# Low parts of second weight units made by VectorE instead of GpSimd in both mixers

## The chip, the cores and the metric

One Trainium2 chip, one core. The program is one launch of a hand-written kernel with one instruction stream per engine: TensorE (PE), VectorE (DVE), ScalarE (ACT), GpSimd (POOL) and the DMA queue of SyncE (SP). The metric is the device time of a run in microseconds. The kernel before took 2203.5 us (median of 3 runs, 2201.97 to 2205.84).

## The reference

Two blocks are applied to one sequence of 256 tokens with 1024 features, all in float32. The first block has two layers; each is a token mixer and then a mixture of 32 experts. The second is an attention layer and a Fourier layer, each with a feed-forward part. The change lies in the two token mixers:

```python
proj = h @ w_in                       # 1024 -> 5152, split into q, k, v, gates, ...
o_f = gla_chunked(q, k, v, lg_f, True)
o_b = flip(gla_chunked(flip(q), flip(k), flip(v), flip(lg_b), False))
o_a = merge_heads(rms_norm(o_f + o_b, gla_norm_g)) * silu(g_g)
y_a = o_a @ w_a
...
o_b2 = diff_attention(dq, dk, dv, lam, rel_bias)
y_b = merge_heads(rms_norm(o_b2, subn_g) * (1.0 - lam_init)) @ w_b
merged = sigmoid(gate_a) * y_a + sigmoid(gate_b) * y_b
return merged @ w_o
```

## The kernel before

A float32 product is made of three rounded ones (`mm3`): both the weights and the activations are split into a high part, the value rounded to fp32r, and a low part, the value less the high part. TensorE sums low x high, high x low and high x high.

Weights come from memory in blocks of 1 MB (`load`, on SP's queue) into slots of `ring`. Each block is split into two *units*. `unit` notes a unit in the list `units` with the name of the engine (`by`) that makes its low part, and `place` holds its index. ScalarE writes the high part of a unit into one of four buffers `his` (`act_units`, L387, tile `HBr`), and VectorE or GpSimd overwrites the raw weights in the slot with the low part (`low_part`, L393, tile `ringr`). Each unit is then used by 24 matmuls of 128x256 (L410). Its `his` buffer is free for the high part of the unit four places later.

ScalarE and VectorE run in a fixed, written order. So `act_units(act, upto)` stands in it wherever ScalarE is to make high parts, and `dve_units(dve, upto)` where VectorE is to make those low parts that are its own; `ahead(name)` is the place of a unit plus four, or the end of its series. GpSimd's stream, `pool_program`, is a set of small loads and then simply all of its low parts in the order of `units`, each as soon as its high part is there.

A mixer has 28 blocks, so 56 units, in this order: qk (2 blocks), v (2), dq (2), dk (2), dv (2), gg (2), gate (8), branch a (2), branch b (2), o (4). In both mixers GpSimd makes all their low parts, but for the first block of layer 0, which is VectorE's. `pe_mixer`, `act_mixer` and `dve_mixer` write out the order of each engine. TensorE goes through the blocks in that order and has small pieces between them: one step of the `mods` product (a matrix-vector product for the modulation vectors of later layers, 8 matmuls), and the recurrent and attention pieces. VectorE evacuates each block from PSUM (for instance `dve_dproj`, L1015, `dve_dv`, L1041), updates the GLA states (`dve_states`, L1178 and L1182), copies the row of modulations (L734), masks the scores, normalizes (`dve_anorm`: reciprocal L762, products L1260 and L1262), adds the bias to the logits (L1310), takes their maximum (L1313, L1315), mixes the two softmaxes (`dve_mixed`, L1327 to L1333), gates the branch outputs (`dve_branch`, L1407 and L1410) and makes low halves of activations (`dve_half`, L1687). L628 evacuates the bias of layer 0's attention. Four PSUM banks (`bank`) are handed out in turn to all of this, so that a bank not evacuated holds up the matmul that is next in turn.

Of the kernel before, what the change touches and what calls it, by code (L numbers as in the profile page):

```python
# [224 lines left out]
def build(nc, A, out):  # L225
    CST_W = sum(w for _, w in CONST_COLS.values())
    with ExitStack() as ctx:
# [198 lines left out]
        def sp_fm(sp, name, W, a0, by):  # L426

            load(sp, name, by_rows(W[:, a0:a0 + 256]), 8, 256)
            for m in range(2):
                unit((*name, m), name, 8, 256, lambda v, m=m: v[:, :, m * 128:(m + 1) * 128], by)  # L430

        def sp_tm(sp, name, W, a0, by):

            load(sp, name, by_rows(W[:, a0:a0 + 256]), 8, 256)
            for m in range(2):
                unit((*name, m), name, 8, 256, lambda v, m=m: v[:, m * 4:(m + 1) * 4, :], by)
# [519 lines left out]
        def sp_mixer(sp, l):  # L956
            W = A["w_in"][l]

            def fm(what, g, a):
                sp_fm(sp, (what, l, g), W, a, "pool")  # L960

            def branch(which, w, g):
                name = ("branch", l, which, g)
                load(sp, name, by_rows(w[:, g * 512:(g + 1) * 512]), 4, 512)
                for m in range(2):
                    unit((*name, m), name, 4, 512, lambda v, m=m: v[:, :, m * 256:(m + 1) * 256], "pool")
# [9 lines left out]
            sp_tm(sp, ("v", l, 0), W, 512, "pool")  # L976
            if l == 0:
                sp_mods(sp, 1)
            sp_tm(sp, ("v", l, 1), W, 768, "pool")
# [9 lines left out]
            sp_tm(sp, ("dv", l, 0), W, 2592, "pool")  # L989
            sp_mods(sp, 2 if l == 0 else 1)  # L990
            sp_tm(sp, ("dv", l, 1), W, 2848, "pool")
# [12 lines left out]
            for g in range(4):  # L1004
                sp_fm(sp, ("o", l, g), A["w_out"][l], g * 256, "pool")
                sp_mods(sp, (1, 2, 3, 1)[g])
# [564 lines left out]
        def dve_mixer(dve, l, m):  # L1571
            M = mods[:, l * 48:(l + 1) * 48]
            lam_init = 0.8 - 0.6 * math.exp(-0.3 * l)
            dve.wait_ge(*pe_unit["qk", l, 0, 1])
            dve.op.tensor_scalar(m.qT, bank["qk", l, 0][:, :], 0.125, None, ALU.mult).then_inc(*dve_mix.inc("qk", l, 0))
            dve_mods(dve, l)
            dve_lr(dve, l, m)
            dve.wait_ge(*pe_unit["qk", l, 1, 1])
            dve.op.tensor_copy(m.kT, bank["qk", l, 1][:, :]).then_inc(*dve_mix.inc("qk", l, 1))
            dve_mods(dve, 1 - l)  # L1580
            dve_z(dve, l, m)
            dve_mods(dve, 1)
            for g in range(2):
                if g:
                    dve_decay(dve, l, m)
                dve.wait_ge(*pe_unit["v", l, g, 1])
                dve.op.tensor_copy(v3(m.vt, 2)[:, :, sl(g)], v3(bank["v", l, g][:, :], 2)).then_inc(*dve_mix.inc("v", l, g))
                dve_mods(dve, 1)
# [9 lines left out]
            dve_dproj(dve, l, m, 0, 0)  # L1598
            dve_mods(dve, 1)
# [4 lines left out]
            dve_dproj(dve, l, m, 0, 1)  # L1604
            dve_mods(dve, 1)
# [3 lines left out]
            dve_dproj(dve, l, m, 1, 0)  # L1609
            dve_mods(dve, 1)  # L1610
            dve_states(dve, l, m, 0)
            dve_dnorm(dve, l, m, 0, 0)
            dve_dproj(dve, l, m, 1, 1)
            dve_mods(dve, 1)
            dve_states(dve, l, m, 1)
            dve_dnorm(dve, l, m, 0, 1)
            dve_dv(dve, l, m, 0)
            dve_mods(dve, 1)
            dve_states(dve, l, m, 2)
            dve_dnorm(dve, l, m, 1, 0)  # L1620
            dve_dv(dve, l, m, 1)
            dve_mods(dve, 1)
            for n in range(4):
# [5 lines left out]
                if n < 2:  # L1629
                    dve_gg(dve, l, m, n)  # L1630
                if n == 3:
# [6 lines left out]
            for u in range(11):  # L1638
# [17 lines left out]
                if u >= 3 and u % 2 == 0:  # L1656
                    dve_values(dve, l, m, (u - 4) // 2)
            dve_branch(dve, l, m, "a", 3)
# [6 lines left out]
            for g in range(4):  # L1665
                dve_branch(dve, l, m, "b", g)
# [10 lines left out]
            for g in range(4):  # L1677
                dve.wait_ge(*pe_unit["o", l, g, 1])
# [1558 lines left out]
```

## Time and profile before

| | |
|---|---|
| median of three runs | 2203.5 us |
| span of the profiled execution | 2198.2 us |
| TensorE busy | 2101.3 us, 96% |
| VectorE busy | 986.7 us, 45% |
| ScalarE busy | 711.6 us, 32% |
| GpSimd busy | 285.1 us, 13% |
| first mixer | from about 53 to 317 us of the span |
| second mixer | from about 798 to 1064 us |
| mean granted TensorE clock | 0.989 of full |

The span is the time from the first to the last instruction of one profiled execution; a run's time has a few microseconds around it. The page's chain of work that ended last goes for 81% of the span through TensorE, 10% through DMA and 5% through VectorE. A busy TensorE is one whose matmuls follow each other; the ends of matmuls are modelled. Below, the idle time before an instruction is given in brackets with what ended it.

### The profile page before, as it was taken

Reading aid. Unit: us, or ns where it says so; the run is one execution under the profiler, and the core shown is the slowest. Engines: PE = TensorE matmul, PEld = TensorE weight load, DVE = VectorE, ACT = ScalarE, POOL = GpSimd, SP = SyncE. Lnnn points to the kernel's source line nnn. Section 1 sums busy time; section 2 is a strip of 40 time slices with the busy share of each in tenths; the row PEclk is TensorE's granted clock in tenths of the full one; section 3 lists DMA queues with packets and bytes.
Section 4 is the critical chain, followed back from the end, with each engine's and each line's share of the span. In section 5 each row is a group of like instructions: output and inputs, shape, how many; then the busy total and the mean of one; then the engine's idle time right before and its main releaser. Section 6 shows DMA issues by size and latency. Waiting matters only on the chain.

```text
span 2198.2 us, 30903 instructions
## 1 busy us (share of the span) xinstructions
PE 2101.3 (96%) x13133; PEld 1419.7 (65%) x13133; DVE 986.7 (45%) x1926; ACT 711.6 (32%) x1295; POOL 285.1 (13%) x145
## 2 busy tenths in 40 slices
PE   6999999999989989999999999899998999999999
PEld 3777784444434558877644444444764699978997
DVE  3465752222212237566322222221346587757776
ACT  3434431111101144454222111111213655566554
POOL 4554520000000035455000000000000000000000
PEclk8999999999999999999999999999999999999999
DMA  9965779999999997667799999999556285245550
GB/s 350 329 230 192 262 293 382 421 421 420 421 419 421 421 359 244 223 230 306 286 409 416 421 421 421 420 421 412 173 198 233 94 273 187 97 139 192 173 194 36
DMA packets 193594, 657.35 MB, mean 299 GB/s; under 512 B 12923, under 2 KB 116837, under 8 KB 131880
## 3 DMA queue, kind: packets, MB, share of 16 engines
q1 hardware_dynamic: 190784, 651.74, 76.4%
q8 instruction: 108, 1.77, 0.3%
q0 software_dynamic: 1184, 2.08, 0.3%
q10 hardware_dynamic: 1480, 1.45, 0.2%
q14 instruction: 38, 0.31, 0.0%
HBM read 654.17 MB, written 1.06 MB: 298 GB/s over the span
## 4 chain that ended last, share of the span: by engine, by line
PE 81%; DMA 10%; DVE 5%; ACT 2%; issue 1%; POOL 1%; SPq 0%; DVEq 0%; ACTq 0%; POOLq 0%
PE ps L410 79%; DMA ring<-in_w_expert_in 5%; DMA ring<-in_w_in 2%; DMA hT<-in_w_expert_in 1%; DMA HB<-in_w_expert_out 1%; DVE AR L762 1%; PE ps L2086 1%; DVE ARr L1687 0%; PE ps L2760 0%; PE ps L2582 0%; PE ps L1999 0%; POOL cols L522 0%; ACT HBr L387 0%; POOL wup L543 0%; DVE ringr L393 0%
## 5 line engine op out<-in xcount | busy, mean ns | idle before, releaser
L410 PE MATMUL ps<-ring,AR 128*64 128x512 f32 (+2 forms) x1952 | 531.3, 581 | 14.4 <-DMA ring<-in_w_expert_in 7.3
L410 PE MATMUL ps<-XLr,HBr 128*128 128x256 f32 x1280 | 371.7, 290 | 14.5 <-POOL ringr L393 5.0
L410 PE MATMUL ps<-hTr,ringr 128*128 128x256 f32 x1280 | 364.3, 285 | 0.0
L410 PE MATMUL ps<-hTr,HBr 128*128 128x256 f32 x1280 | 364.1, 284 | 0.0
L393 POOL TENSOR_TENSOR ringr<-ring,HBr 128x1024 fp32r<-128x1024 f32 x110 | 267.3, 2449 | 728.4 <-ACT HBr L387 728.2
L410 PEld LDWEIGHTS ps<-ring,AR 128*64 128x64 f32 (+1 forms) x1952 | 183.8, 142 | 271.1 <-issue 248.8
L410 PE MATMUL ps<-AR 128*128 128x128 f32 (+6 forms) x1928 | 327.8, 326 | 5.4 <-DVE AR L2030 2.8
L387 ACT ACTIVATE HBr<-ring 128x1024 fp32r<-128x1024 f32 x260 | 266.1, 1051 | 185.2 <-PE ps L410 161.4
L410 PEld LDWEIGHTS ps<-AR 128*128 128x128 f32 (+2 forms) x1928 | 218.8, 180 | 88.2 <-issue 66.7
L410 PEld LDWEIGHTS ps<-XLr,HBr 128*128 128x128 f32 x1280 | 247.7, 194 | 33.1 <-issue 18.0
L410 PEld LDWEIGHTS ps<-hTr,ringr 128*128 128x128 f32 x1280 | 247.9, 194 | 2.2 <-issue 1.2
L410 PEld LDWEIGHTS ps<-hTr,HBr 128*128 128x128 f32 x1280 | 247.6, 193 | 0.0
L393 DVE TENSOR_TENSOR ringr<-ring,HBr 128x1024 fp32r<-128x1024 f32 x150 | 179.2, 1223 | 76.6 <-ACT HBr L387 76.3
L2078 DVE SCALAR_TENSOR_TENSOR AR<-AR,ps 128x512 f32<-128x512 f32 x32 | 22.1, 690 | 374.5 <-ACT AR L2073 374.5
L410 PE MATMUL ps<-HB,AR 128*64 128x512 f32 x448 | 172.2, 593 | 0.5 <-DMA HB<-in_w_expert_out 0.5
L2073 ACT ACTIVATE AR<-ps 128x512 f32<-128x512 f32 x32 | 19.2, 599 | 436.7 <-PE ps L410 436.7
L2137 DVE SCALAR_TENSOR_TENSOR ARr<-ps,smal,ARr 128x512 fp32r<-128x512 f32 x64 | 45.2, 747 | 228.3 <-ACT ARr L2128 222.1
L410 PE MATMUL ps<-HBr,ARr 128*128 128x512 f32 x416 | 135.9, 395 | 0.0
L2128 ACT ACTIVATE ARr<-ps,smal 128x512 fp32r<-128x512 f32 x64 | 40.7, 685 | 207.6 <-PE ps L410 207.6
L410 PE MATMUL ps<-hT,AR 128*64 128x512 f32 x232 | 104.6, 593 | 1.2 <-DMA hT<-in_w_expert_in 1.2
L410 PE MATMUL ps<-XL,AR 128*64 128x512 f32 x232 | 104.7, 593 | 0.0
L410 PE MATMUL ps<-ring,crep 128*32 128x512 f32 x704 | 95.3, 621 | 4.9 <-DVE mods L724 4.3
(322 smaller groups left out, 2723.0 us busy)
## 6 DMA issues: line engine op xcount, KB each, us to landing
ring<-in_w_expert_in SPq DMA_DIRECT2D x151, 1024.0 KB, 20.2
ring<-in_w_expert_out SPq DMA_DIRECT2D x77, 1024.0 KB, 18.0
ring<-in_mod_w SPq DMA_DIRECT2D x48, 1024.0 KB, 6.7
ring<-in_ffn_w_up SPq DMA_DIRECT2D x44, 1024.0 KB, 5.2
ring<-in_w_in SPq DMA_DIRECT2D x40, 1024.0 KB, 5.8
ring<-in_w_ada SPq DMA_DIRECT2D x40, 1024.0 KB, 7.6
HB<-in_w_expert_in SPq DMA_DIRECT2D x33, 1024.0 KB, 21.6
HB<-in_w_expert_out SPq DMA_DIRECT2D x23, 1024.0 KB, 19.4
```

The source lines that it names most:

```text
L387: act.op.activation(hi, raw, ACT.Copy).then_inc(*act_hi.inc(*name))
L393: lane.op.tensor_tensor(lo, sel(chunk(of, k, w)), hi.bitcast(F32), ALU.subtract).then_inc(*count.inc(*name))
L410: return pe.op.matmul(out_, lhsT, rhs, start=start, stop=stop, **kw)
L762: dve.op.reciprocal(rs[:, 0:n], rs[:, 0:n]).then_inc(*dve_norm.inc(tag, "rstd"))
L2073: act.op.activation(m.th["th", l, p], bank["up", l, p, 0][:, :], ACT.Tanh, scale=0.5).then_inc(*act_moe.inc("th", l, p))
L2078: dve.op.scalar_tensor_tensor(t, t, 1.0, bank["up", l, p, 0][:, :], ALU.add, ALU.mult).then_inc(*dve_moe.inc("gated", l, p))
L2086: t = pe.op.transpose(bank["turn", l, p][:, k * 128:(k + 1) * 128], by_twos(m.th["th", l, p], k), ident)
L2128: act.op.activation(m.y["y", l, p][1][:, sl(half, 512)], bank["down", l, p, half][:, :], ACT.Copy, scale=m.gp["gp", l, p]).then_inc(*act_m ...
L2137: dve.op.scalar_tensor_tensor(yr[:, sl(2 + half, 512)], bank["down", l, p, half][:, :], m.gp["gp", l, p], yr[:, sl(half, 512)].bitcast(F32 ...
```

## The change

The blocks of the two mixers that had "pool" as the maker of their low parts, except the first block of layer 1, now have it for their first unit only; the second unit has "dve". In `dve_mixer` calls of a new helper `units_past` are put between VectorE's steps, so that it makes its low parts there. Twice in the score loop (n = 2 and 3) a wait for the gate block is put ahead of the call.

```diff
 def sp_fm(sp, name, W, a0, by):
-        unit((*name, m), name, 8, 256, lambda v, m=m: v[:, :, m * 128:(m + 1) * 128], by)
+        unit((*name, m), name, 8, 256, lambda v, m=m: v[:, :, m * 128:(m + 1) * 128], ("pool", "dve")[m] if by == "both" else by)
...
             def fm(what, g, a):
-                sp_fm(sp, (what, l, g), W, a, "pool")
+                sp_fm(sp, (what, l, g), W, a, "both")
...
         def dve_mixer(dve, l, m):
...
+            def units_past(*name):
+                dve_units(dve, min(ahead(name), place.get(name, 0) + 4))
+
+            if l == 1:
+                units_past("qk", l, 0, 0)
             dve.wait_ge(*pe_unit["qk", l, 0, 1])
             dve.op.tensor_scalar(m.qT, bank["qk", l, 0][:, :], 0.125, None, ALU.mult).then_inc(*dve_mix.inc("qk", l, 0))
+            units_past("qk", l, 0, 1)
...
             dve_dproj(dve, l, m, 0, 0)
+            units_past("dq", l, 0, 1)
             dve_mods(dve, 1)
...
             dve_dproj(dve, l, m, 1, 0)
+            units_past("dk", l, 0, 1)
             dve_mods(dve, 1)
             dve_states(dve, l, m, 0)
...
             dve_dv(dve, l, m, 0)
+            units_past("dv", l, 0, 1)
...
                 if n < 2:
                     dve_gg(dve, l, m, n)
+                    units_past("gg", l, n, 1)
+                else:
+                    dve.wait_ge(*pe_unit["gate", l, n - 2, 1])
+                    units_past("gate", l, n - 2, 1)
                 if n == 3:
                     dve_anorm(dve, l, m, 0)
...
                 if u < 6:
+                    units_past("gate", l, u + 2, 0)
                     dve_mods(dve, 1)
                 elif u < 9:
+                    units_past("branch", l, "a", (u - 6) // 2, u % 2)
                     dve_branch(dve, l, m, "a", u - 6)
...
             for g in range(4):
+                units_past("branch", l, "b", g // 2, g % 2)
                 dve_branch(dve, l, m, "b", g)
...
             for g in range(4):
+                units_past("o", l, g, 0)
                 dve.wait_ge(*pe_unit["o", l, g, 1])
```

The same one-line change stands in `sp_tm` and `branch`, and `units_past` also behind the evacuations of the second qk block, of v, dq 1, dk 1, dv 1 and ahead of the last branch a product.

## Rows read from the trace of the kernel before

**Rows 1.** The page's busy times by engine, share of the span, count of instructions.

```profile
PE 2101.3 (96%) x13133; PEld 1419.7 (65%) x13133; DVE 986.7 (45%) x1926; ACT 711.6 (32%) x1295; POOL 285.1 (13%) x145
```

**Rows 2.** The page's groups: line, engine, count | busy us, mean ns | idle before.

```profile
L393 POOL TENSOR_TENSOR ringr<-ring,HBr 128x1024 fp32r<-128x1024 f32 x110 | 267.3, 2449 | 728.4 <-ACT HBr L387 728.2
...
L393 DVE TENSOR_TENSOR ringr<-ring,HBr 128x1024 fp32r<-128x1024 f32 x150 | 179.2, 1223 | 76.6 <-ACT HBr L387 76.3
```

**Rows 3.** Windows of the two mixers: length, busy us by engine (count), clock, DMA, GB/s.

```profile
53.00:317.00 264.00, 254.70 (x1924) 205.72 (x1925) 149.88 (x233) 104.43 (x164) 128.58 (x54) 0.98 0.72 257
...
798.00:1064.00 266.00, 258.44 (x1981) 209.63 (x1982) 165.52 (x261) 117.22 (x191) 131.79 (x54) 0.99 0.70 254
```

**Rows 4.** TensorE's waits from 53 to 317 us: total, times, longest.

```profile
PE ps L410 <- POOL ringr L393: 5.0, 1, 5.0
```

**Rows 5.** Single lines of VectorE: duration ns min/median/max, first and last start, forms.

```profile
L1315 DVE TENSOR_SCALAR smal<-smal x16: 169/170/2322, 188.8 to 988.1; 128x2 f32<-128x2 f32 x16
...
L1687 DVE TENSOR_TENSOR ARr<-AR,ARr x16: 412/418/2424, 276.8 to 1028.3; 128x256 fp32r<-128x256 f32 x16
```

**Rows 6.** Timeline of GpSimd: start, us, instruction, idle before it.

```profile
842.34 13.17 POOL L393 TENSOR_TENSOR ringr<-ring,HBr 128x1024 fp32r<-128x1024 f32 x5 [6.42 <-ACT HBr L387]
```

**Rows 7.** Timeline of TensorE at the second mixer's start.

```profile
803.63 0.35 PE L410 MATMUL ps<-XLr,HBr 128*128 128x256 f32 x1 [0.31 <-DVE XLr L889]
```

**Rows 8.** Timeline of ScalarE, VectorE and TensorE behind block dv0, first mixer.

```profile
129.34 1.99 ACT L387 ACTIVATE HBr<-ring 128x1024 fp32r<-128x1024 f32 x2
...
130.92 2.99 DVE L1182 SCALAR_TENSOR_TENSOR AR<-AR,smal,ps 64x128 f32<-64x128 f32 x8 [0.93 <-PE ps L410]
...
131.69 0.70 PE L410 MATMUL ps<-AR,cst 128*128 128x512 f32 x1 [0.37 <-DVE AR L1182]
```

**Rows 9.** Timeline of TensorE at the modulation row, second mixer.

```profile
843.97 0.55 PE L690 MATMUL ps<-cst,modrow 128*128 128x128 f32 x3 [0.23 <-DVE modrow L734]
```

**Rows 10.** Timeline of VectorE and TensorE, a-norm to unit 28, first mixer.

```profile
174.45 3.35 DVE L762 RECIPROCAL AR<-AR 128x512 f32<-128x512 f32 x1 [0.60 <-ACT AR L748]
...
177.84 2.92 DVE L1260 SCALAR_TENSOR_TENSOR AR<-AR,smal 128x512 f32<-128x512 f32 x1
...
183.99 0.69 DVE L628 COPY biasB<-ps 128x512 f32<-128x512 f32 x1 [0.63 <-PE ps L410]
...
187.09 0.39 PE L410 MATMUL ps<-XLr,HBr 128*128 128x256 f32 x1
```

**Rows 11.** Timeline of VectorE and TensorE in the logits loop, second mixer.

```profile
956.55 2.25 DVE L1329 TENSOR_TENSOR smal<-smal 128x1 f32<-128x1 f32 x1
...
961.47 2.46 DVE L1333 SCALAR_TENSOR_TENSOR AR<-AR,smal 128x256 f32<-128x256 f32 x1
...
964.07 0.41 PE L1341 MATMUL ps<-cst,AR 128*128 128x128 f32 x2 [0.98 <-DVE AR L1333]
```

**Rows 12.** Timeline of VectorE, ScalarE and TensorE at branch a, first mixer.

```profile
241.02 0.68 DVE L1407 SCALAR_TENSOR_TENSOR AR<-AR,ps 128x512 f32<-128x512 f32 x1
...
241.23 1.04 ACT L387 ACTIVATE HBr<-ring 128x1024 fp32r<-128x1024 f32 x1
...
246.68 0.64 PE L410 MATMUL ps<-ring,crep 128*32 128x512 f32 x4 [0.67 <-DVE mods L724]
```

**Rows 13.** Timeline of VectorE and TensorE in the output projections of both mixers.

```profile
276.79 2.76 DVE L1687 TENSOR_TENSOR ARr<-AR,ARr 128x256 fp32r<-128x256 f32 x2 [3.31 <-ACT ARr L1569]
...
283.26 0.38 PE L410 MATMUL ps<-ARr,HBr 128*128 128x256 f32 x1 [0.62 <-DVE ARr L1687]
...
1027.12 0.39 PE L410 MATMUL ps<-ARr,HBr 128*128 128x256 f32 x1 [1.03 <-DVE ARr L1687]
```

**Rows 14.** TensorE behind its longest stop in a mixer: timeline, then the window's row.

```profile
102.18 1.90 PE L410 MATMUL ps<-ring,crep 128*32 128x512 f32 x8 [1.73 <-DVE mods L724]
...
102.00:106.00 4.00, 3.82 (x18) 2.16 (x19) 0.13 (x2) 0.00 (x0) 0.00 (x0) 0.57 1.05 369
```

**Rows 15.** Waits of SP's DMA queue from 240 to 420 us.

```profile
SPq L342 <- PE ps L410: 154.9, 32, 17.8
```

More of the change, by code:

```diff
@@ L435, in sp_tm @@
             for m in range(2):
-                unit((*name, m), name, 8, 256, lambda v, m=m: v[:, m * 4:(m + 1) * 4, :], by)
+                unit((*name, m), name, 8, 256, lambda v, m=m: v[:, m * 4:(m + 1) * 4, :], ("pool", "dve")[m] if by == "both" else by)
         def blocks_of(first):
@@ L965, in branch @@
                 for m in range(2):
-                    unit((*name, m), name, 4, 512, lambda v, m=m: v[:, :, m * 256:(m + 1) * 256], "pool")
+                    unit((*name, m), name, 4, 512, lambda v, m=m: v[:, :, m * 256:(m + 1) * 256], ("pool", "dve")[m])
             if l == 0:
@@ L975, in sp_mixer @@
                 sp_mods(sp, 2)
-            sp_tm(sp, ("v", l, 0), W, 512, "pool")
+            sp_tm(sp, ("v", l, 0), W, 512, "both")
             if l == 0:
                 sp_mods(sp, 1)
-            sp_tm(sp, ("v", l, 1), W, 768, "pool")
+            sp_tm(sp, ("v", l, 1), W, 768, "both")
             if l == 1:
@@ L988, in sp_mixer @@
             sp_mods(sp, 1)
-            sp_tm(sp, ("dv", l, 0), W, 2592, "pool")
+            sp_tm(sp, ("dv", l, 0), W, 2592, "both")
             sp_mods(sp, 2 if l == 0 else 1)
-            sp_tm(sp, ("dv", l, 1), W, 2848, "pool")
+            sp_tm(sp, ("dv", l, 1), W, 2848, "both")
             sp_mods(sp, 2 if l == 0 else 1)
@@ L1004, in sp_mixer @@
             for g in range(4):
-                sp_fm(sp, ("o", l, g), A["w_out"][l], g * 256, "pool")
+                sp_fm(sp, ("o", l, g), A["w_out"][l], g * 256, "both")
                 sp_mods(sp, (1, 2, 3, 1)[g])
@@ L1579, in dve_mixer @@
             dve.op.tensor_copy(m.kT, bank["qk", l, 1][:, :]).then_inc(*dve_mix.inc("qk", l, 1))
+            units_past("qk", l, 1, 1)
             dve_mods(dve, 1 - l)
@@ L1587, in dve_mixer @@
                 dve.op.tensor_copy(v3(m.vt, 2)[:, :, sl(g)], v3(bank["v", l, g][:, :], 2)).then_inc(*dve_mix.inc("v", l, g))
+                units_past("v", l, g, 1)
                 dve_mods(dve, 1)
@@ L1604, in dve_mixer @@
             dve_dproj(dve, l, m, 0, 1)
+            units_past("dq", l, 1, 1)
             dve_mods(dve, 1)
@@ L1613, in dve_mixer @@
             dve_dproj(dve, l, m, 1, 1)
+            units_past("dk", l, 1, 1)
             dve_mods(dve, 1)
@@ L1621, in dve_mixer @@
             dve_dv(dve, l, m, 1)
+            units_past("dv", l, 1, 1)
             dve_mods(dve, 1)
@@ L1657, in dve_mixer @@
                     dve_values(dve, l, m, (u - 4) // 2)
+            units_past("branch", l, "a", 1, 1)
             dve_branch(dve, l, m, "a", 3)
```

## The prediction

> **What bounds the kernel now.** I read the page's busy times first. TensorE is busy 96% of the span, VectorE 45%, GpSimd 13% [rows 1]. So less work on GpSimd pays only where TensorE waits for it. The groups by line show one low part at 2.45 us on GpSimd and 1.2 us on VectorE [rows 2]. The two mixers are the stretches 53 to 317 and 798 to 1064 us, 264 and 266 us long. In them TensorE is busy 254.7 and 258.4 us, and GpSimd makes 54 low parts in each, in 128.6 and 131.8 us [rows 3]. It is half idle and is not the bound.
>
> TensorE's waits in the first mixer name GpSimd once, for 5.0 us [rows 4]. That is at 53.25 us, behind the first part GpSimd makes, which is a first unit and stays with it. In the second mixer the waits of TensorE don't name GpSimd. What idle time is left, 264 - 254.7 = 9.3 and 266 - 258.4 = 7.6 us, bounds any gain to about 17 us; it mostly ends on VectorE, the engine that the change loads.
>
> The other thing to see is in VectorE's durations. A two-element multiply takes 169 ns at best and 2322 at worst, a 128x256 difference 412 and 2424 [rows 5]. The long ones lie over GpSimd's low parts, whose densest stretch is five in a row, 13.17 us from 842.34 [rows 6]. So fewer GpSimd parts give VectorE time back. What decides is where on TensorE's path that time lies, and where the new parts lie.
>
> The Trainium skill, "SBUF — State Buffer", section "Who interferes with whom", says that a VectorE instruction with two SBUF inputs and a GpSimd one that reads SBUF exclude each other for a whole instruction. The trace agrees for the differences, 2.42 against 0.41 us. By that rule the moved parts, with two SBUF inputs themselves, can be held up behind GpSimd too; the dearer sum that this would give is rival (c), worked out from rows.
>
> **The change part by part.** Units are numbered k = 0 to 55 in a mixer; the first unit of each block is even. The block of units 0 and 1 stays as it is in both mixers. So 27 parts a mixer move, 54 in all: 54 x 2.45 = 132 us leave GpSimd, 54 x 1.22 = 66 us come to VectorE [rows 2]. No DMA is issued or moved, and ScalarE's high parts stay. The low part of k goes behind the evacuation of k-2 as a rule; TensorE needs it after unit k-1, which is 24 matmuls at some 0.12 us apart, 3 us. An evacuation of 0.69 and a part of 1.22, 1.9 us, fit under it, so TensorE hardly ever waits for a new part itself; without that cover each would cost up to 1.9. The price is in what stands behind the parts on VectorE. I went through both mixers in order of time, VectorE against ScalarE's high parts and TensorE's units; what is not named below came out hidden.
>
> *Starts.* The 5.0 us at 53.25 stay: 0. At the second mixer's start TensorE waits 0.31 us for a VectorE difference [rows 7], stretched by the part of unit 3, which leaves: -0.3.
>
> *States.* After blocks dk0, dk1 and dv0 VectorE evacuates, then copies or updates eight state pieces; TensorE's next multiply waits for the first two, already 0.26 to 0.37 us. The new part comes between. For dk0 it ends about 0.25 us after the pieces could start. For dv0 the high part that it needs is itself late: ScalarE makes it from 129.34, the first of two in 1.99 us, so it is there at 130.39 and the new part runs to 131.65, where the pieces began at 130.92 [rows 8]: +0.75. For dk1 the same reading gives +0.4. Sum 1.4 in mixer 0 and 1.3 in mixer 1; bounds 0 and 3 x 1.22 = 3.7 each.
>
> *Modulation row, mixer 1.* The part of unit 11 lands ahead of the row's copy, which TensorE awaits, 0.23 us now [rows 9]: +0.8, between 0 and 1.2. In mixer 0 the same copy shifts, but a small lambda product behind it, stretched by 1.1 us now, loses that, and the wait of 1.73 us shrinks as much: 0.
>
> *The new wait.* At n = 3 of the score loop VectorE now waits for gate 1's second unit, which TensorE ends at 179.4 us, then makes a part, behind GpSimd's until 180.2: to 181.3. Queued behind it is the first a-norm, which began at 174.45 [rows 10]. Its reciprocal takes 3.35, its product 0.7 where it took 2.92, the next 0.7: done at 186.0. Then come the gla copy and four bias evacuations, 0.7 us apart; the first began at 183.99. TensorE needs the third bias bank for unit 28, which began at 187.09. Now it comes at 188.5: +1.5. Mixer 1 has no bias evacuations; the logits slip 3 us, and through ScalarE's exponentials, root and tanh unit 32 comes 1.1 later. TensorE's wait of 0.98 us for the mixed weights there lies behind three steps, from 956.55 to 963.93 us, each stretched by some 2 us beside GpSimd, and goes [rows 11]: -1.0. Bounds of the new wait: 0, and 3 a mixer (the logits' slip).
>
> *Branch units.* The part of unit 43 needs a high part that ScalarE makes from 241.23 us, while the branch product it now precedes began at 241.02 [rows 12]. VectorE loses some 2 us there and gets back 2 at the smax step before it. TensorE's next wait is 0.67 us at 246.68: I make it +0.4, and the part of unit 45 adds 0.2. Sum 0.6; in mixer 1, with less given back, 1.1. Bounds -0.7 (the wait goes) and 2.4.
>
> *Output projection.* From 276.79 to 284.8 VectorE is the chain: halves, branch product, halves. The part of unit 49 goes straight into it. The stretched half at 276.79 stays, since beside it runs unit 50's part, a first one. TensorE's waits of 0.62 and 1.03 us for halves [rows 13] grow by 1.2 each; the bounds are 0 and 1.2. Behind them TensorE is gapless to 317 us, and the last three parts are hidden under units 50 to 54.
>
> Mixer 0: 1.4 + 1.5 + 0.6 + 1.2 = 4.7. Mixer 1: -0.3 + 1.3 + 0.8 + 1.1 - 1.0 + 1.1 + 1.2 = 4.2. Together 8.9 us.
>
> *Clock.* After stops of 0.23 and 1.73 us TensorE had a mean grant of 0.57 from 102 to 106 us, so part of it at the 1.2 GHz level: 4 x 0.43 = 1.7 us lost [rows 14]. The stops of 1.3 us in the trace brought none. In the output projections the stops grow to some 2.1 and 2.5 us in all: I count one spell each, 3.4 us, between 0 and three spells, 5.1.
>
> *Behind the mixers.* The weight loads wait for TensorE to free their buffers, 154.9 us in all from 240 to 420 us [rows 15]; so the experts' stream starts later by the same, and the delay passes on whole. Sum: 2198.2 + 8.9 + 3.4 = 2210.5 us of span. The median shown lies 2203.5 - 2198.2 = 5.3 above the profiled span: 2215.8.
>
> **Rivals.** (a) Faster: the time given back decides. Its place is the logits loop, where the smax and mixed-weight steps are stretched and TensorE waits behind them [rows 11, 12]. If the high parts are always there before VectorE asks, the new parts fall in its idle time, and the waits of 0.67, 0.31, 0.58 (through a tanh) and 0.98 us go, with one clock spell of 1.7: 2203.5 - 4.2 = 2199.3. Against it: ScalarE makes several of these high parts later than VectorE's next step began [rows 8, 12].
> (b) No change: parts lengthen VectorE where TensorE has slack, and the prices above cancel the relief: -2 to +4, about 2204.5. Against it: the output projection has no slack [rows 13].
> (c) Slower by more: the moved parts are stretched as the old differences are [rows 5], each held for the rest of a GpSimd part. If 8 of those on the path take 1.2 us more (2.42 for 1.22) and a third spell comes, 12.3 + 9.6 + 1.7 = 23.6: about 2227. Against it: most GpSimd parts end before their neighbour's evacuation does.
> (d) That the parts don't move: each is still made behind one test of its owner's name; under 1%, and the time would stay 2203.5.
>
> **How the numbers follow.** Forecast: 0.66, with everything from 5 us slower (no spells, the smaller bounds) to 19; (a) 0.14; (b) 0.15; (c) 0.05. A measurement of this kernel tells about 0.2%, 4.4 us. Slower 0.70, same 0.16, faster 0.14. The range 2203 to 2223 leaves out most of (a) and (c).
>
> **What would show it.** GpSimd's busy time about 135 us over 56 parts, VectorE's 986.7 + 66, less some 20 of stretching, about 1030. Waits of TensorE on the two state lines near 1 us each; a-norm's reciprocal at about 181.2; unit 28 after a wait of 1.5 us on the bias copies; waits near 1.8 and 2.2 us in the output projections, with a granted clock under 1 behind them. No wait on GpSimd but the first. Wrong if VectorE is ahead at the scores and halves in spite of its parts, or if the clock stays whole; the second alone takes 3.4 us off.

## The result and the profile of the changed kernel

The changed kernel took 2209.2 us (median of 16 runs) and the kernel before 2203.4 us (16 runs on the same chip): 5.8 us slower, a ratio of 1.0027 with a 95% interval of 1.002 to 1.0034. One of the 16 runs of after took 5321.7 us; without this disturbed run its median is 2208.9 us, and it is left out of all means below. Slower was forecast, and the time lies in the range, but the forecast slowdown of 12.3 us was more than twice the measured one.

The page of after, busy times by engine, and the two groups of low parts (busy us, mean ns | idle before), to set against [rows 1, 2]:

```profile
PE 2105.0 (95%) x13133; PEld 1425.2 (65%) x13133; DVE 993.9 (45%) x1980; ACT 710.7 (32%) x1295; POOL 153.4 (7%) x91
...
L393 DVE TENSOR_TENSOR ringr<-ring,HBr 128x1024 fp32r<-128x1024 f32 x204 | 248.2, 1237 | 118.4 <-ACT HBr L387 97.5
...
L393 POOL TENSOR_TENSOR ringr<-ring,HBr 128x1024 fp32r<-128x1024 f32 x56 | 135.6, 2424 | 862.7 <-ACT HBr L387 862.6
```

The 54 parts have moved. GpSimd is 131.7 us lighter, as counted. VectorE has 69.0 us more of low parts (1.28 each) but only 7.2 us more work in all, since the rest of its instructions became some 60 us shorter. TensorE waits for VectorE all the same. Its waits in the first mixer (40 to 330 us: total, times, longest), then its waits on the state pieces and output halves in the second (780 to 1085 us), in after:

```profile
PE ps L410 <- POOL ringr L393: 4.5, 1, 4.5
PE ps L410 <- DVE ARr L1711: 2.5, 3, 1.1
PE ps L410 <- DVE AR L1182: 1.7, 2, 1.0
PE ps L410 <- DVE mods L724: 1.4, 2, 0.8
...
PE ps L690 <- DVE modrow L734: 0.9, 1, 0.9
...
PE ps L410 <- DVE biasB L628: 0.5, 1, 0.5
...
PE ps L410 <- DVE ARr L1711: 2.4, 3, 1.1
...
PE ps L410 <- DVE AR L1182: 1.7, 2, 1.0
```

L1711 of after is L1687 of before. Before, the halves cost 0.9 and 1.3 us of waiting in the two mixers and L1182 0.7 us in each. The wait of 0.98 us for the mixed weights (L1333) isn't in the list of after.

What each place did to TensorE's path is read from the start of one and the same matmul in both traces. Timeline of TensorE in after; these answer to [rows 14, 8, 10, 12, 13] in the first mixer and to [rows 7, 9, 11, 13] in the second:

```profile
100.87 1.06 PE L410 MATMUL ps<-ring,crep 128*32 128x512 f32 x8 [0.61 <-DVE mods L724]
...
129.87 1.13 PE L410 MATMUL ps<-AR,cst 128*128 128x512 f32 x2 [1.02 <-DVE AR L1182]
...
186.43 0.38 PE L410 MATMUL ps<-XLr,HBr 128*128 128x256 f32 x1
...
245.66 1.07 PE L410 MATMUL ps<-ring,crep 128*32 128x512 f32 x8 [0.83 <-DVE mods L724]
...
283.36 0.39 PE L410 MATMUL ps<-ARr,HBr 128*128 128x256 f32 x1 [1.02 <-DVE ARr L1711]
...
806.17 0.38 PE L410 MATMUL ps<-XLr,HBr 128*128 128x256 f32 x1
...
847.25 0.66 PE L690 MATMUL ps<-cst,modrow 128*128 128x128 f32 x4 [0.94 <-DVE modrow L734]
...
967.70 0.44 PE L1341 MATMUL ps<-cst,AR 128*128 128x128 f32 x2
...
1032.43 0.39 PE L410 MATMUL ps<-ARr,HBr 128*128 128x256 f32 x1 [1.02 <-DVE ARr L1711]
```

| the matmul behind | before | after | after less before |
|---|---|---|---|
| the stop at 102 us | 102.18 | 100.87 | -1.31 |
| the states | 131.69 | 129.87 | -1.82 |
| the new wait (unit 28) | 187.09 | 186.43 | -0.66 |
| branch a | 246.68 | 245.66 | -1.02 |
| the output halves | 283.26 | 283.36 | +0.10 |
| mixer 1, start | 803.63 | 806.17 | +2.54 |
| mixer 1, row | 843.97 | 847.25 | +3.28 |
| mixer 1, mixed weights | 964.07 | 967.70 | +3.63 |
| mixer 1, output halves | 1027.12 | 1032.43 | +5.31 |

Read the differences between neighbouring lines, not the values. A spell at the lower clock that falls in one execution and not in another shifts all that follows, and that is most of what lies between 283 and 804 us: 1.5 us are the spell in the output projection. Another 1.3 us come from a spell that both executions have. In before it lies at 317 us, ahead of a wait for VectorE that hides most of it, in after at 326 us, under gapless matmuls (granted clock 0.57 from 317 to 321 us and 0.58 from 326 to 330 us).

The clock is read from windows (length, busy us by engine (count), granted clock, DMA share, GB/s). In after, the stretch of [rows 14] and those behind the two output projections:

```profile
102.00:106.00 4.00, 4.00 (x34) 4.00 (x35) 0.00 (x0) 0.90 (x1) 0.00 (x0) 1.00 1.02 419
292.00:296.00 4.00, 4.00 (x24) 4.00 (x23) 0.42 (x1) 0.00 (x0) 0.00 (x0) 0.57 1.01 418
1033.00:1037.00 4.00, 3.81 (x21) 3.51 (x20) 1.89 (x6) 1.80 (x2) 0.42 (x1) 0.57 1.01 428
```

In before the windows from 292 and from 1033 us have a grant of 1.00 and that from 102 us 0.57. So two spells at the 1.2 GHz level came, as forecast, and one went, which was not.

### The profile page after: what moved, and what is told of

It reads as the page before. It is cut to its first block, busy times and chain, and to the rows that moved or that the text cites. A ratio compares the mean times of both kernels' runs of the same rounds, so it can differ in the third digit from the quotient of the medians.

```text
span 2207.6 us, 30907 instructions
## 1 busy us (share of the span) xinstructions
PE 2105.0 (95%) x13133; PEld 1425.2 (65%) x13133; DVE 993.9 (45%) x1980; ACT 710.7 (32%) x1295; POOL 153.4 (7%) x91
## 3 DMA queue, kind: packets, MB, share of 16 engines
q8 instruction: 109, 1.79, 0.3%
## 4 chain that ended last, share of the span: by engine, by line
PE 76%; DMA 11%; DVE 8%; ACT 2%; issue 2%; POOL 1%; SPq 0%; DVEq 0%; ACTq 0%; POOLq 0%
PE ps L410 74%; DMA ring<-in_w_expert_in 7%; DMA ring<-in_w_in 2%; DVE AR L762 2%; DMA hT<-in_w_expert_in 1%; DVE ringr L393 1%; ACT HBr L387 1%; PE ps L2110 1%; DVE ARr L1711 0%; PE ps L2784 0%; DVE AR L1182 0%; ACT AR L1321 0%; PE ps L2606 0%; DVE AR L1310 0%; DVE smal L1313 0%
## 5 line engine op out<-in xcount | busy, mean ns | idle before, releaser
L393 DVE TENSOR_TENSOR ringr<-ring,HBr 128x1024 fp32r<-128x1024 f32 x204 | 248.2, 1237 | 118.4 <-ACT HBr L387 97.5
L393 POOL TENSOR_TENSOR ringr<-ring,HBr 128x1024 fp32r<-128x1024 f32 x56 | 135.6, 2424 | 862.7 <-ACT HBr L387 862.6
```

The source lines that it names most:

```text
L393: lane.op.tensor_tensor(lo, sel(chunk(of, k, w)), hi.bitcast(F32), ALU.subtract).then_inc(*count.inc(*name))
```

## The experiments

Each kernel was run beside the kernel before on the same chip. After had a group of its own (before 2203.4 us, 16 runs), then came three: the a kernels (before 2203.6 us, 30 runs), the b, c and d kernels (2203.7, 26 runs), the e and f kernels (2202.9, 12 runs). Executions of one kernel spread over some 8 us (before: 2199.3 to 2207.4). Much of that is spells at the lower clock, which one execution has and another hasn't. So beside the medians I split each run: its span times one less its mean granted clock is the time lost to the clock, the rest is net of the clock. This split is an estimate: it counts a spell in full also where a wait hides it, as the one at 317 us in before. The clock is recorded to three digits, 1.1 us either way for a single run; the table has means over all runs, with their standard errors, in us (for after over 15).

| kernel | runs | median | ratio to before, 95% | net of clock | lost to clock |
|---|---|---|---|---|---|
| before, with a | 30 | 2203.6 | | 2173.6 +- 0.5 | 28.0 +- 0.6 |
| before, with b to d | 26 | 2203.7 | | 2174.4 +- 0.4 | 27.6 +- 0.5 |
| before, with e and f | 12 | 2202.9 | | 2174.1 +- 0.5 | 27.3 +- 0.9 |
| after | 16 | 2209.2 | 1.0027 (1.002 to 1.0034) | 2178.6 +- 0.6 | 28.8 +- 0.8 |
| a1_o0_gpsimd | 11 | 2205.9 | 1.001 (1.0001 to 1.0019) | 2176.0 +- 0.7 | 27.8 +- 0.7 |
| a2_norm_first | 10 | 2207.7 | 1.0023 (1.0014 to 1.0032) | 2175.6 +- 0.8 | 30.2 +- 1.0 |
| a3_dv_dq | 8 | 2209.4 | 1.0028 (1.0018 to 1.0039) | 2177.8 +- 0.5 | 29.8 +- 0.8 |
| a4_all_three | 11 | 2200.8 | 0.999 (0.9981 to 0.9999) | 2172.5 +- 0.7 | 27.2 +- 1.0 |
| b1_left_out | 11 | 2199.0 | 0.9977 (0.9968 to 0.9986) | 2169.6 +- 0.8 | 27.6 +- 1.0 |
| b2_all_vector | 4 | 2232.1 | 1.0129 (1.0114 to 1.0144) | 2195.2 +- 0.6 | 35.7 +- 0.9 |
| c1_first_only | 9 | 2208.0 | 1.002 (1.0008 to 1.0032) | 2176.1 +- 0.7 | 30.2 +- 1.2 |
| d1_free_halves | 12 | 2202.2 | 0.9995 (0.9986 to 1.0005) | 2172.0 +- 0.8 | 29.2 +- 1.3 |
| e1_weights_first | 7 | 2197.4 | 0.9969 (0.9958 to 0.998) | 2167.5 +- 0.5 | 27.6 +- 0.9 |
| e2_dq_by_layer | 6 | 2195.6 | 0.9966 (0.9954 to 0.9978) | 2168.6 +- 2.1 | 25.2 +- 2.3 |
| f_changed_again | 6 | 2210.7 | 1.0038 (1.0024 to 1.0053) | 2178.7 +- 0.5 | 31.3 +- 1.6 |

My theory was the prediction's: the parts cost where they stand in front of a VectorE step that TensorE waits for, and the clock answers to the stops. The rivals were that the relief decides, and that the moved parts are stretched beside GpSimd.

### One place at a time: a1, a2, a3, a4

a1 gives the parts of the first o block, units 48 and 49, back to GpSimd:

```diff
-                sp_fm(sp, ("o", l, g), A["w_out"][l], g * 256, "both")
+                sp_fm(sp, ("o", l, g), A["w_out"][l], g * 256, "both" if g else "pool")
```

> The changed kernel, with the low part of the second unit of the first output-projection block (unit 49) given back to GpSimd, in both mixers. Theory (the parts cost by standing in VectorE's chain, and by the clock spell that the longer stop brings): the stops of TensorE in front of the last halves fall from 2.2 us a mixer (1.15 + 1.02) to about 1.2 and the half-clock spells at 292 and 1033 us go; 2209.2 becomes 2209.2 - 2 x 1.2 - up to 3.4 = 2203.5 to 2207. Rival (GpSimd's stretching of VectorE is what counts): the part back on GpSimd stretches the neighbouring steps as before, and the time stays within 1 us of 2209.

Measured 2205.9, inside the expectation: two parts of 54 make 3.3 of the 5.8 us. TensorE's waits of a1 from 270 to 330 us, and the window behind the first output projection:

```profile
PE ps L410 <- DVE ARr L1711: 1.3, 2, 1.0
...
288.00:296.00 8.00, 8.00 (x79) 7.73 (x78) 3.48 (x6) 2.60 (x4) 1.25 (x2) 1.00 1.01 421
```

The wait for the halves is 1.3 us where after has 2.5, and the clock stays whole. With 1.2 us of waiting and 1.5 of spell given back in each mixer it would be 5.4 us if the spells came in every execution. It is 3.3, which fits spells that come only in some; net of the clock it is 2.6 +- 0.9, for the 2.4 of waiting.

a2 puts the first a-norm ahead of the wait for the gate unit and the part:

```diff
-                else:
-                    dve.wait_ge(*pe_unit["gate", l, n - 2, 1])
-                    units_past("gate", l, n - 2, 1)
                 if n == 3:
                     dve_anorm(dve, l, m, 0)
+                if n >= 2:
+                    dve.wait_ge(*pe_unit["gate", l, n - 2, 1])
+                    units_past("gate", l, n - 2, 1)
```

> The changed kernel, with the wait for gate 1 and the part behind it placed behind the first a-norm, as the norm needs nothing of either. Theory: the norm's reciprocal begins at about 174 us again, TensorE's wait on the bias copies (0.5 us, and about 0.7 more between its logits matmuls) goes, and in mixer 1 unit 32 no longer slips by 0.9; together 2 us less, 2207. Rival (the wait is hidden, since TensorE has slack in the logits loop): within 0.5 us of 2209.

Measured 2207.7. The timeline of VectorE in a2 shows the order that was asked for, to set against [rows 10] and against after's below it (the second fence):

```profile
173.72 3.35 DVE L762 RECIPROCAL AR<-AR 128x512 f32<-128x512 f32 x1 [0.60 <-ACT AR L748]
177.10 2.91 DVE L1260 SCALAR_TENSOR_TENSOR AR<-AR,smal 128x512 f32<-128x512 f32 x1
180.04 0.69 DVE L1262 TENSOR_TENSOR AR<-AR 128x512 f32<-128x512 f32 x1
180.65 1.22 DVE L393 TENSOR_TENSOR ringr<-ring,HBr 128x1024 fp32r<-128x1024 f32 x1
```

```profile
177.65 1.79 DVE L393 TENSOR_TENSOR ringr<-ring,HBr 128x1024 fp32r<-128x1024 f32 x1 [5.63 <-PE ps L410]
179.36 3.34 DVE L762 RECIPROCAL AR<-AR 128x512 f32<-128x512 f32 x1
182.74 0.75 DVE L1260 SCALAR_TENSOR_TENSOR AR<-AR,smal 128x512 f32<-128x512 f32 x1
```

In after VectorE stands idle for 5.63 us with the a-norm queued behind the wait, and the reciprocal starts 5.6 us later than in a2 (6.7 counted from the same matmul, as after's trace runs 1.1 us ahead there). It gets 2.2 us of that back from an unstretched product. The part itself takes 1.79 us there for 1.22. In a2 TensorE has no wait on VectorE from 175 to 200 us, and the slips that after has there, 1.16 us in the first mixer and 0.91 before the tanh in the second, are gone from the trace. The medians, 2207.7 and 2209.2, have overlapping intervals: that this edit gains is shown by the trace and by the net times (2175.6 against 2178.6), not by the medians.

a3 leaves the dv blocks to GpSimd and moves the part behind the dq evacuations from ahead of the modulation row's copy to behind it:

```diff
-            sp_tm(sp, ("dv", l, 0), W, 2592, "both")
+            sp_tm(sp, ("dv", l, 0), W, 2592, "pool")
...
             dve_dproj(dve, l, m, 0, 0)
-            units_past("dq", l, 0, 1)
             dve_mods(dve, 1)
+            units_past("dq", l, 0, 1)
```

> The changed kernel, with both dv blocks' second parts on GpSimd again and the dq blocks' parts placed behind the copy of the modulation row. Theory: TensorE's waits on the states fall from 0.67 and 1.01 to 0.37 each in both mixers (-1.9 in all) and on the modulation row from 0.94 to 0.23 (-1.4); 3.3 us less, 2206. Rival (what is saved at one wait is paid at the next): 2209, with the same waits further on.

Measured 2209.4, a miss: nothing gained. The waits and the clock of a3 at the place (waits from 96 to 145 us, then the window):

```profile
PE ps L410 <- DVE mods L724: 1.7, 1, 1.7
PE ps L410 <- DVE AR L1182: 0.7, 2, 0.4
...
PE ps L690 <- DVE modrow L734: 0.2, 1, 0.2
...
102.00:106.00 4.00, 3.50 (x17) 2.19 (x18) 0.41 (x3) 0.00 (x0) 0.00 (x0) 0.62 1.08 383
```

The states' waits are back at before's 0.7 us, and the row's wait at 0.2, as expected. But TensorE now waits 1.7 us in one piece for the mods step again, as before did, and the lower clock is back behind it. b1, further down, shows why the stop was short in after. With no new part at all it is 0.61 us, because a small lambda product ahead of the mods step (L1275) takes 0.22 us where it took 1.33 in before. In after the part stands ahead of the row's copy and adds 0.7 us to the row's wait; in a3 it stands behind the copy, ahead of the mods step, and adds 1.1 us to the stop.

In its trace TensorE's path through both mixers is some 2.1 us shorter than in after, spells left out. Over the runs it is 0.8 +- 0.8 us shorter net of the clock, with 1.0 +- 1.2 us more lost to the clock. That the spell ate what the states gained fits the trace; the runs don't show it.

a4 is all three edits in one kernel.

> All three edits at once: unit 49 and the dv seconds on GpSimd, the a-norm ahead of the gate wait, the dq parts behind the row copy. Theory: the prices add, 2.4 + 2 + 3.3 = 7.7 us off and two clock spells (3.4) with them: 2209.2 - 7.7 - 0 to 3.4 = 2198 to 2201.5, below the kernel before (2203.4). Rival (the relief of VectorE and the prices cancel anyway): 2203 to 2205, no different from before.

Measured 2200.8, as expected, 8.4 us under after. The three medians one by one give back 3.3, 1.5 and nothing, only 4.8. Net of the clock they do add up: 2.6 + 3.0 + 0.8 = 6.4 us against 6.1 for a4. The rest is clock time, where a4 has 27.2 and after 28.8 us. So three places hold more than the whole of the 5.8 us: what is left of the change is a small gain.

### The relief alone, all parts moved, and one mixer alone: b1, b2, c1

b1 leaves the low parts of the second units out: nobody makes them, and TensorE multiplies with the high part in their place, so the matmuls are as many and as long. The weights' low parts of these units are missing from the result.

```diff
-                 ... ("pool", "dve")[m] if by == "both" else by)
+                 ... ("pool", "none")[m] if by == "both" else by)
```

> What GpSimd's parts cost VectorE, by itself: the low parts that the change moves are made by nobody. TensorE uses the high part in their place (same matmuls, same high parts; so the weights' low parts of second units are missing from the result). The kernel before less half of GpSimd's low parts, with none on VectorE. Theory (relief is real but small, since it is bounded by TensorE's idle time in the mixers): 2203.4 - 2 to 6 = 2197.5 to 2201.5; the stretched steps beside second units go, among them the three from 956 to 964 us with the wait of 0.98 behind them. Rival (the relief is what nearly paid for the parts): 2190 to 2196.

Measured 2199.0, as expected: 4.8 us faster than before. That is what taking 54 parts from GpSimd is worth when VectorE gets none of them; rival (a), which had 4.2 us for it, sized the relief well, and the change then spends 5.8 + 4.8 = 10.6 us on the 54 new parts (9.0 net of the clock, 2178.6 less 2169.6). b1 keeps the change's two waits for the gate block: its first a-norm also starts behind 5.6 us of idle time. But with nothing stretched beside it TensorE has no wait there, so these waits don't spoil the comparison. Busy times of b1, then its TensorE at the stop at 102 us:

```profile
PE 2100.8 (96%) x13133; PEld 1420.3 (65%) x13133; DVE 928.0 (42%) x1926; ACT 711.4 (32%) x1295; POOL 151.4 (7%) x91
...
99.72 0.66 PE L691 MATMUL ps<-cst,modrow 128*128 128x128 f32 x4 [0.23 <-DVE modrow L735]
100.98 1.06 PE L411 MATMUL ps<-ring,crep 128*32 128x512 f32 x8 [0.61 <-DVE mods L725]
```

VectorE has the same 1926 instructions as in before and 58.7 us less work. Of these, 4.8 us were on TensorE's path. The starts of the same matmuls in the two traces show where, 5.0 us in all with the spell at 102 us left out: 1.1 at the stop at 102 us (1.73 to 0.61), 0.8 behind the tanh in each mixer, 0.6 around branch a of the first mixer, 0.4 at the second mixer's start, 0.3 at its first state wait and 1.0 at the mixed weights. The clock is whole from 102 to 106 us.

b2 moves the first units too, so VectorE makes all low parts behind the same calls.

> The other end: VectorE makes the low parts of both units of each changed block, in the same places of its order; GpSimd makes only the two of layer 1's first block. Theory (each part costs by standing in the chain at the states, row, branches, output projection; first units' parts need fresher high parts): another 2 to 5 parts a mixer on the path, 2209.2 + 4 to 12 = 2213 to 2221. Rival (GpSimd's stretching is the main cost, and with it gone altogether VectorE has time for all): 2203 to 2207, faster than the change.

Measured 2232.1, far over the expectation of 2213 to 2221. TensorE's waits in b2, first mixer (53 to 320 us), and one of the second (798 to 1080 us):

```profile
PE ps L410 <- DVE AR L1182: 3.9, 2, 2.1
PE ps L410 <- DVE mods L724: 3.9, 2, 3.3
...
PE ps L410 <- DVE ringr L393: 2.8, 2, 2.2
PE ps L690 <- DVE modrow L734: 2.1, 1, 2.1
...
PE ps L410 <- DVE ringr L393: 3.3, 2, 2.7
```

I had added a second part of 1.2 us at each place with a price. The states and the row did grow so (0.4, 1.0 and 2.1 us for no, one and two parts on the longest of L1182). But now TensorE also waits for the parts themselves, up to 2.7 us. The cover that the prediction named, an evacuation and one part in 3 us, is just gone with two parts: 0.69 + 2 x 1.22 = 3.1 us. That sum alone doesn't give a wait of 2.7 us; where the rest comes from wasn't tested. The wait for the mods step at branch a grew most, from 0.7 to 3.3 us in the first mixer. In means, 20.8 us are net of the clock and 8.1 are lost to the clock.

c1 makes the change in the first mixer only.

```diff
-                 ... ("pool", "dve")[m] if by == "both" else by)
+                 ... ("pool", "dve" if name[1] == 0 else "pool")[m] if by == "both" else by)
```

> The change in the first mixer alone; in the second one GpSimd makes the second units' parts as before (the gate wait stays in VectorE's order). Theory (about half of the cost is in each mixer, as TensorE's starts moved by some 3 us over each): 2206 to 2207. Rival (one of the mixers gains by the relief and the other pays all): 2203 or 2209.

Measured 2208.0, a microsecond over. Net of the clock it costs 1.7 us, and 2.6 +- 1.3 are lost to the clock. The intervals of c1 and after overlap, so the medians don't tell the two mixers' shares apart; in c1's trace TensorE's wait of 1.0 us for L1333 in the second mixer is back. Its second mixer isn't quite that of before: the gate wait alone, with GpSimd's parts as before, makes TensorE's logits 0.5 us later, which it didn't in b1.

### Freeing the halves: d1, e1, e2

What a4 left in the output projection is the stretched first half, 2.76 us for two where two take 0.75 [rows 13]. d1 is a4 with unit 50, the part that GpSimd made beside it, on VectorE behind the last merged halves:

```diff
-                sp_fm(sp, ("o", l, g), A["w_out"][l], g * 256, "both")
+                sp_fm(sp, ("o", l, g), A["w_out"][l], g * 256, ("pool", "dve", "both", "both")[g])
...
             for g in range(4):
-                units_past("branch", l, "b", g // 2, g % 2)
+                if g < 2:
+                    units_past("branch", l, "b", g // 2, g % 2)
```

> The kernel with all three edits, and beside them the part of unit 50 (first unit of output-projection block 1) on VectorE, placed with unit 51's behind the last merged half, so that no part of GpSimd's runs beside the first merged half, which was stretched from 0.41 to 2.42 us in both mixers. Theory (stretching costs exactly where the stretched step is in TensorE's chain): the half takes 0.42, TensorE's waits in front of the last halves shrink by some 1.3 us a mixer, 2200.8 - 2 to 3 = 2198. Rival (the halves wait for ScalarE's high halves anyway): 2200.8, unchanged.

Measured 2202.2, a miss of 4 us. VectorE and GpSimd in d1, then what TensorE waited for from 270 to 330 us:

```profile
276.71 0.76 DVE L1713 TENSOR_TENSOR ARr<-AR,ARr 128x256 fp32r<-128x256 f32 x2 [3.75 <-ACT ARr L1569]
...
282.65 2.35 DVE L393 TENSOR_TENSOR ringr<-ring,HBr 128x1024 fp32r<-128x1024 f32 x2
284.92 2.39 DVE L1821 SCALAR_TENSOR_TENSOR smal<-mods,cols 128x8 f32<-128x8 f32 x1
...
284.74 2.54 POOL L393 TENSOR_TENSOR ringr<-ring,HBr 128x1024 fp32r<-128x1024 f32 x1 [9.52 <-ACT HBr L387]
...
PE ps L410 <- DVE AR L1823: 1.0, 1, 1.0
```

The halves are free, as meant. But a product of 128x8, the first step of the router's weights, now falls beside the next GpSimd part and takes 2.39 us where it took 0.16 in after, and TensorE waits 1.0 us for what follows it. The Trainium skill, "SBUF — State Buffer", section "Who interferes with whom", has this rule: a VectorE instruction with two SBUF inputs contends with a GpSimd one that reads SBUF, and the port pair that they share is an exclusive lock. The trace agrees, 2.39 against 0.16 us. The intervals of d1 and a4 overlap, so the medians don't show that d1 is slower than a4; they show that the gain didn't come.

e1 is d1 with these two parts behind the router's weights instead of ahead of them.

> As d1_free_halves, but the parts of units 50 and 51 behind the router's weight product instead of ahead of it. In d1 the halves had lost their stretching (0.76 us for two instead of 2.76), but the weight product, now 2.4 us later, met GpSimd's next part, took 2.39 us instead of 0.16, and TensorE waited 1.04 us for it and fell to the lower clock for 3.4 us. Theory: this order keeps the gain and the new wait goes; TensorE's last halves stop shrinks by 1.3 us a mixer with no wait behind; 2200.8 - 2.5 = 2198.3. Rival (the time only moves to the next wait, the modulation row or the x update): 2201 to 2202.

Measured 2197.4, as expected. VectorE in e1:

```profile
281.69 0.75 DVE L1713 TENSOR_TENSOR ARr<-AR,ARr 128x256 fp32r<-128x256 f32 x2
282.36 0.16 DVE L1821 SCALAR_TENSOR_TENSOR smal<-mods,cols 128x8 f32<-128x8 f32 x1
...
283.30 2.35 DVE L393 TENSOR_TENSOR ringr<-ring,HBr 128x1024 fp32r<-128x1024 f32 x2
```

The same parts a microsecond later: 4.8 us between the medians of d1 and e1 (two groups of runs, but before differs by only 0.8 us between them). The traces have 2.1 us of it, the waits of 1.0 and 1.1 us that e1 lacks; d1's has a spell behind both of them (granted clock 0.57 from 290 and 0.58 from 1034 us).

e2 is e1 with the dq part ahead of the row's copy in the first mixer, as the change has it, and behind it in the second, as a3 has it.

```diff
             dve_dproj(dve, l, m, 0, 0)
+            if l == 0:
+                units_past("dq", l, 0, 1)
             dve_mods(dve, 1)
-            units_past("dq", l, 0, 1)
+            if l == 1:
+                units_past("dq", l, 0, 1)
```

> e1_weights_first, with the dq blocks' parts ahead of the row copy in layer 0 (as in the change) and behind it in layer 1. In the changed kernel TensorE stood 0.94 + 0.61 us there in layer 0 and kept the upper clock; with the parts behind the copy it stood 0.23 + 1.75. Theory: 0.4 us less, and 1.7 less in those executions in which the longer stop brings the lower clock: 0.5 to 2 us under e1, 2196.5 to 2198. Rival: equal to e1.

Measured 2195.6, a little better than expected and the best of all: 7.3 us under before (ratio 0.9966, 0.9954 to 0.9978), 15.1 under the changed kernel in the same group. The windows of e2 behind the row and behind the two output projections:

```profile
102.00:106.00 4.00, 4.00 (x35) 4.00 (x35) 0.00 (x0) 0.98 (x1) 0.00 (x0) 1.00 1.03 424
288.00:296.00 8.00, 8.00 (x73) 8.00 (x72) 2.20 (x5) 3.83 (x7) 2.39 (x1) 1.00 1.00 421
1030.00:1038.00 8.00, 8.00 (x72) 8.00 (x72) 2.28 (x5) 3.83 (x7) 2.39 (x1) 1.00 0.88 363
```

All three places are free of the spell. e1's profile has it at 102 us (0.57) and behind the first output projection:

```profile
290.00:294.00 4.00, 4.00 (x24) 4.00 (x23) 0.00 (x0) 0.00 (x0) 0.00 (x0) 0.57 1.02 422
```

In e1 TensorE doesn't wait for the halves at all; from 268 to 290 us its only wait in the profile is one of 0.3 us for a transfer. So a spell at that place doesn't need the stops for the halves. That e2 beats e1 is not shown by the runs: their intervals overlap.

### The two kernels again: f_changed_again, f_before_again

> The changed kernel once more, for the clock and for a comparison on the same chip. If the spells at the lower clock behind the output projections (292 and 1033 us) come from the stops of 2.2 us there, they stand in most executions' profiles, in this one at two, one or none of the two places; if they are chance, this profile has its extra spells elsewhere. Time 2209 +- 1.5. The stops themselves (1.15 + 1.02, 0.67, 1.01, 0.94 us) are to come out the same to 0.02 us.

Measured 2210.7 against 2202.9: 7.8 us slower here, 5.8 in the first comparison. Net of the clock both give the same, 2178.7 and 2178.6; the 2 us between them fit what is lost to the clock, 31.3 +- 1.6 against 28.8 +- 0.8. The time is just over the expected 2209 +- 1.5. The stops came out the same, and a spell stands in both mixers: from 292 us as before (0.59), and in the second some 10 us later than the first time (0.58 from 1043 to 1047 us).

> The kernel before once more, a profile alone. If the spell at 102 us comes from its stops of 0.23 + 1.73 us, it is there again, and none at 292 and 1033; time 2200 to 2207.

Measured 2202.5, one run. The spell at 102 us is there again, behind stops of 0.23 and 1.73 us (0.64 from 102 to 106 us), and the clock is whole from 292 to 296 and from 1032 to 1040 us: as expected. This execution had a span of 2200.7 us, and the one profiled in the beginning 2198.2; the two traces lie within 1 us of each other up to 1060 us and are then parted by spells in the experts.

## Why the prediction was right or wrong

**What failed** is the size of two terms of the sum. The path through the mixers was priced at 8.9 us and took 4.9, and the clock at 3.4 us and took 1.1 +- 0.9. The mechanism of the path (parts that stand ahead of a VectorE step for which TensorE waits, less a relief elsewhere) was the right one. That of the clock was right in part: it left out that the spell at 102 us would go, and it took each spell as certain.

**The bound and the direction** held. The change relieves an engine that nobody waited for and loads one that TensorE waits for. No wait on GpSimd but the first was there before or is there after.

**The moved work** held: 54 parts, 135.6 us over 56 left on GpSimd (135 forecast). Rival (c), that the moved parts are stretched like the differences, falls: VectorE's group of low parts grew by 69.0 us for 54 of them, 1.28 each, for 1.22 forecast. Five took 1.8 to 2.0 us, four of them behind the gate waits.

**VectorE's load** was forecast at 1030 us and is 993.9. I had counted 20 us of stretching given back; it is 58.7, measured by b1. This is the figure that was furthest out: I looked at the minimum and the maximum of a few lines [rows 5] and never summed the stretching over all of VectorE's instructions. Little of it reached the sum, since 4.8 of the 58.7 us were on TensorE's path.

**The path, term by term**, from the shift of the same matmul in the two traces:

| term | forecast | measured |
|---|---|---|
| mixer 0: stop at 102 us | 0 | -0.4 |
| mixer 0: states | 1.4 | 1.0 |
| mixer 0: new wait | 1.5 | 1.2, of which 0.3 came back |
| mixer 0: branch | 0.6 | -0.8, of which -0.6 a transfer |
| mixer 0: output projection | 1.2 | 1.8, of which 0.6 that transfer's |
| mixer 1: start | -0.3 | -0.4 |
| mixer 1: states | 1.3 | 0.8 |
| mixer 1: row | 0.8 | 0.7 |
| mixer 1: through the tanh | 1.1 | 0.9 |
| mixer 1: mixed weights | -1.0 | -1.35 |
| mixer 1: branch | 1.1 | 0.5 |
| mixer 1: output projection | 1.2 | 1.1 |
| sum | 8.9 | 4.9 |

The measured sum is 2.5 + 2.4. The runs, net of the clock, give 2178.6 less the 2174.0 of before's 68 runs, 4.6 +- 0.7. Every term of mixer 1 has the forecast sign, and but for a transfer's wait no place came up that the prediction had not named. The 0.60 us for a transfer is a wait in before's trace that after hasn't, since the halves hold TensorE there longer (timeline of TensorE in before):

```profile
279.95 1.07 PE L410 MATMUL ps<-ring,crep 128*32 128x512 f32 x8 [0.60 <-DMA ring<-in_w_ada]
```

So branch and output projection of mixer 0 are best read together: 1.0 measured, 1.8 forecast. Of the gap of 4.0 us the branches and output projections make 1.5, the states 0.9 and the new wait with what follows it 0.8; each of these was priced for a VectorE somewhat later than it came. The other 0.8 are mostly gains that I had too small: at the stop, and at the mixed weights.

A part of this is the relief. I took back only the steps that I saw stretched right beside a wait. b1 shows relief also behind both tanhs (0.8 us each) and around branch a (0.6), and after keeps 0.3 of each of the first two. But the relief isn't the one root. At the states of the first mixer b1 waits just as before does (0.7 us for two on L1182), and there each part was simply priced 0.1 us too high: in after the part behind dv0 runs from 127.95 us for 1.22, and the next step starts at 129.09, 0.08 us ahead of the part's recorded end. At the stop at 102 us the relief was the forecast 1.1 us, and it was the part that cost less, 0.7 us. For the branches and output projections no run takes the gap apart. After the move most small steps of the logits loop are unstretched. The longest two-element multiply takes 862 ns in after, where it took 2322 [rows 5] (ns min/median/max, first and last start):

```profile
L1315 DVE TENSOR_SCALAR smal<-smal x16: 169/170/862, 188.5 to 992.7; 128x2 f32<-128x2 f32 x16
```

The states and the new wait were sized nearly right one by one. The three waits behind dk0, dk1 and dv0 grew by 0.12, 0.29 and 0.64 us where I had 0.25, 0.4 and 0.75; the a-norm's reciprocal, forecast for 181.2, started at 179.36 in a trace that runs 1.8 us ahead of before's there, so at 181.2.

**The output projection** held: 1.2 forecast, 1.1 measured in the second mixer (waits of 1.15 and 1.02 us for one of 1.03), and a1 shows it on the chip. It is the dearest place of the change.

**The clock** was forecast at 3.4 us: one spell of 1.7 in each output projection. Both came in the profile of after. Two things are missing from the term. The spell at 102 us, which I had listed as before's own [rows 14], went. I had set the relief of the lambda product against the part and priced the place at zero; in fact the relief shortened the last stop from 1.73 to 0.61 us, with the part's cost on the row's wait ahead of it, and I didn't ask what that would do to the clock. b1 has the same 0.61 us without any part there, and a whole clock. And spells come in some executions only, one of them where the stops are gone (e1 at 290 us). Measured over the runs it is 28.8 less the 27.7 of before's 68 runs, 1.1 +- 0.9 us, so the term was some 2.3 us too large. With the 4.0 of the path that makes 6.3; the forecast was 12.3 - 5.8 = 6.5 us too slow. That the time lies in the stated range is owed to the range's width: it reaches down to where nothing changes.

**The base** held. I added 5.3 us for what lies between the profiled span and the median. Only 1.8 us of that lie around a span (2200.0 for the 2198.2); the other 3.5 mean that the profiled execution was a short one. For this reason the two profiled spans differ by 9.4 us and the medians by 5.8.

**The rivals.** (a) had the right size for the relief (4.2 forecast, 4.8 in b1) but not the sign of the whole, since the new parts cost 10.6. (b), the prices cancel the relief, was nearest in its mechanism and missed in size: the relief cancels 4.8 of 10.6. (d) falls with the counts.

## What to carry to other kernels

Before moving work off an idle engine, sum what its neighbour loses beside it, over all instructions and not the extreme ones, and then ask which of these losses lie on the path: here 58.7 us of relief were worth 4.8. Moved work is cheap wherever the receiving engine waits for the bound engine, and dear in the few chains where the bound engine waits for it; here three kinds of place held the whole loss, and with a handful of small edits nearly the same move became a gain of 7.3 us. When a stop of the bound engine changes, ask what the clock will do behind it too, and leave that term wide: here it differed from one execution to the next.

## What the runs showed of the hardware

A GpSimd low part of 2.4 us costs VectorE 1.09 us on average in this kernel (58.7 us over 54 parts, b1), mostly in steps that are themselves a fraction of that: a 128x8 product 2.39 for 0.16 us (d1 and after), a 128x1 product up to 2249 for 160 ns (L1329 of before).

TensorE's granted clock fell to the 1.2 GHz level behind the stop at 102 us in five of the six profiles where the stop was some 1.7 us in one piece (before, before again, a3, d1, e1; not in a4), and in none of the seven where the last stop was 0.6 us, behind one of 0.2 or 0.9 (after, after again, a1, a2, b1, c1, e2). b2 has a last stop of 0.6 us too, but behind one of 2.1, and there the clock fell. The window of 0.57 over 4 us, 1.7 us lost, is typical of a spell. What decides stays open: a4 has a3's stop and no spell, e1 has a spell at 290 us with no stop over 0.3 us in the 20 us ahead of it, c1 has the two stops of after in the first output projection (1.15 and 1.0 us) and no spell there, and after run again had its second spell 10 us later than the first time.
